# A hybrid decoder layer on one core: delta-rule inverse on pairs of heads, attention masking in one operation, expert row lists built tile by tile

## The chip, the cores and the metric

One core of a Trainium2 chip runs the whole layer in one launch. The metric is the device time of one execution in microseconds, the median of several executions. All matrix products are fp32, most of the expert products are carried by pairs of rounded fp32 parts (fp32r).

## What is computed

The input is 512 tokens of width 1024, to which 16 learned meta tokens are prepended. One layer is computed:

```python
u  = rms_norm(h, norm_mix_w);  p = u @ w_in
o_a = sparse_index_attention(q, k, v, q_idx, k_idx, w_idx)   # 8 heads of 64, top-128 keys per query + 16 meta keys
o_b = gated_deltanet(qkv, z, beta, decay, ...)               # 4 heads of 128, chunked delta rule
h  = h + concat(o_a, o_b) @ w_out
h  = h + moe_ffn(rms_norm(h, norm_ffn_w), ...)               # top-4 of 32 experts, clamped SwiGLU
```

In the delta rule each chunk needs the inverse of a unit lower triangular matrix per head. Attention adds a mask of the selected keys to the scaled scores, takes the row's maximum off, and exponentiates. In the expert layer each token's four experts are chosen by the router's logits; an expert's rows are gathered in blocks of at most 128 ("items"), and its output, weighed by the gate, is added to the result, as is the gate-weighted down bias.

## The kernel before

The kernel writes out every engine's queue by hand, with semaphores between them; `own(...)` on VectorE signals a semaphore and by default waits for the instruction's own end. The stages run one after another. Times below are those of the profiled execution.

**Projections, convolution, index scores** (to 345 us) are outside the change, apart from a seventh small load of weight rows. 

**Delta rule** (345 to 573 us, VectorE loop at line 992, ScalarE at 611, TensorE at 1399, GpSimd at 441). Five chunks, the first of 16 rows and the others of 128. For a chunk, `head_products` (four heads, three products each), `head_decays`, ScalarE's `decays` (four exponentials) and `head_matrix` make the matrix `F_A`; GpSimd cuts it into one masked matrix `F_E` per level (line 448) as soon as `f_A` is signalled. `start_inverse` makes the first inverse `F_D`, a transpose and `transposed_inverse` its transpose `F_Dt`. Then come the levels (6, or 3 in the first chunk). In each, TensorE computes Y = E x Dt for all four heads (line 1414), ScalarE copies Y out of PSUM (line 615), TensorE multiplies it to the updates of D (line 1419) and of Dt (line 1420), and VectorE subtracts them (lines 1008, 1009). Everything else of the chunk before and the chunk after hangs between the levels: `head_rest` (level 1), `residual`, `feed` (2), `new_state` (3), `head_decays` (4), `head_matrix` (5), `outputs` (6) on VectorE; `key_state`, `new_values`, `outputs_and_state`, `head_products` on TensorE, and `rest_products` at the last level. VectorE also runs one of the 48 top-k steps (lines 864 and 865) in each level from 2 on.

**Attention** (573 to 713 us; lines 1050, 1441, 627). 32 heads-by-block, q = 8 j + head, with 128 queries each. TensorE computes the scores of head q + 2, two products, one against the 16 meta keys (line 1447) and one against the real keys (line 1448), then transposes the probabilities of q and multiplies q - 1 by the values. VectorE scales the meta scores (1053), scales and masks the real ones (1055), takes the maximum (1057) and negates it (1058); ScalarE exponentiates (630). The 28 remaining top-k steps stand between the heads, two in each of four heads of the third block.

**Output projection and router** (714 to 807 us; lines 1486 to 1517, 1088 to 1107). SyncE loads the router weights after attention (line 385), and TensorE waits for them before its first transpose (line 1484). For each of four tiles: transposes, 32 instructions of projection (line 1498), `add_mixer`, the mean square on ScalarE, the square root, the normed rows `xraw` (line 1092, written to DRAM by GpSimd at 454), their transposes (1507), logits (1514), the four choices. The projection of tile t + 1 stands in the queue ahead of the router of tile t.

**Tables and down bias** (807 to 852 us). After the last choice: ranks and counts (lines 1522 and 1524), gate transposes (1529), the item code of all choices at once on VectorE (1120 to 1147), sixteen products that turn one-hot matrices into the row lists (1535), then eight products of gates and down bias (1542) that VectorE adds to h (1205). The gather of the first rows follows the lists; h goes to DRAM (477) after the last addition; TensorE transposes the gathered rows (1549) after it.

**Expert loop** (from 852.5 us; line 1590 on TensorE). One pass per item: 24 pieces of 512 KB of weights come through a ring of 12 on SyncE's queue, whose next fetch waits for the pass's first unsplit product (line 1563). Each pass ends in an indirect DMA that adds 128 rows to `acc` (line 495); the result is copied from `acc` at the end.

```python
                    dve.wait_ge(f_lvps, at + 1)
                    if lv != levels(c)[-1]:
                        own(V.tensor_tensor(F_D..., bank(5, n)..., ALU.subtract), wait=False)
                    own(V.tensor_tensor(F_Dt..., bank(6, n)..., ALU.subtract), f_lv)
                    dve.wait_ge(dve_step, counts[dve_step.num])
```

## Time and profile before

| what | value |
|---|---|
| time of the runs, median (lowest to highest of 3) | 2111.54 us (2111.53 to 2115.37) |
| time of the profiled execution | 2112.56 us |
| its span, first to last instruction | 2110.8 us |
| mean granted TensorE clock | 0.900 of full |
| TensorE, VectorE, ScalarE, GpSimd busy | 90%, 69%, 50%, 13% |
| HBM read | 466.62 MB |

The shares are averages over stages with different limits. They have to be read stage by stage, beside the clock that TensorE was granted there: 1.00 is 2.4 GHz and 0.50 is 1.2 GHz. A TensorE that is busy at 0.50 does half as much.

### The profile page before, as it was taken

What the parts mean: (1) busy time and instruction counts of PE and PEld (TensorE: products, weight loads), DVE (VectorE), ACT (ScalarE), POOL (GpSimd) and SP (SyncE); (2) the same over time, 40 slices, a digit from 0 to 9 for tenths busy, and PEclk for the clock granted to TensorE, in tenths of its full rate; (3) what the DMA queues carried; (4) which work ended last, traced back from release to release, by engine and by line L of the source; (5) the groups of instructions that cost most, each with busy time, mean ns of one, the idle gap of its engine ahead of it and who ended that gap; (6) DMA issues with size and microseconds to landing.
All of it is one profiled execution on the core that took longest, in us unless ns stands there. A gap on an engine that the chain in (4) does not pass through costs nothing.

```text
span 2110.8 us, 26916 instructions
## 1 busy us (share of the span) xinstructions
PE 1899.8 (90%) x7975; PEld 1397.2 (66%) x7975; DVE 1453.4 (69%) x2008; ACT 1057.4 (50%) x1396; POOL 266.6 (13%) x284
## 2 busy tenths in 40 slices
PE   5997865676699996999999999999999999999996
PEld 4853332566676544677777777777777777777775
DVE  3323344576576225788888888888888888888885
ACT  2211103111133111567777676776777767777674
POOL 0000000131000000111211112121121211212111
PEclk9998875877755695899999999999999999999998
DMA  8100001000000300899999999999999999999998
GB/s 303 61 1 0 0 12 68 1 1 21 1 1 0 135 30 20 295 351 377 341 379 361 358 377 344 378 357 362 376 344 378 354 368 376 345 378 348 372 375 310
DMA packets 139964, 488.69 MB, mean 232 GB/s; under 512 B 16778, under 2 KB 17876, under 8 KB 139700
## 3 DMA queue, kind: packets, MB, share of 16 engines
q1 hardware_dynamic: 128608, 447.09, 55.9%
q0 software_dynamic: 11200, 41.05, 7.2%
q8 instruction: 23, 0.38, 0.1%
q14 instruction: 17, 0.14, 0.0%
q10 hardware_dynamic: 116, 0.03, 0.0%
HBM read 466.62 MB, written 24.64 MB: 233 GB/s over the span
## 4 chain that ended last, share of the span: by engine, by line
PE 51%; DMA 21%; DVE 15%; ACT 4%; SPq 4%; issue 4%; DVEq 0%; POOL 0%; ACTq 0%; POOLq 0%
DMA ring<-in_w_down 18%; PE psum L1575 5%; PE psum L1577 5%; PE psum L1287 5%; PE psum L1576 5%; DVE w_lo L1169 4%; PE psum L1256 4%; SPq L406 4%; PE psum L1563 3%; PE psum L1498 3%; DMA ring<-in_w_gate_up 2%; PE psum L1448 2%; ACT w_hi L673 2%; PE psum L1466 1%; PE psum L1303 1%
## 5 line engine op out<-in xcount | busy, mean ns | idle before, releaser
L1169 DVE TENSOR_TENSOR w_lo<-ring,w_hi 128x1024 fp32r<-128x1024 f32 x698 | 822.6, 1222 | 191.5 <-ACT w_hi L673 186.8
L673 ACT ACTIVATE w_hi<-ring 128x1024 fp32r<-128x1024 f32 x698 | 715.8, 1055 | 153.2 <-DMA ring<-in_w_gate_up 69.8
L1575 PE MATMUL psum<-w_hi,xe_hi 128*128 128x512 f32 x924 | 390.4, 423 | 0.0
L1577 PE MATMUL psum<-w_hi,xe_lo 128*128 128x512 f32 x924 | 361.5, 391 | 0.0
L1576 PE MATMUL psum<-w_lo,xe_hi 128*128 128x512 f32 x924 | 360.8, 390 | 0.0
L1575 PEld LDWEIGHTS psum<-w_hi,xe_hi 128*128 128x128 f32 x924 | 174.0, 188 | 49.6 <-issue 14.8
L1576 PEld LDWEIGHTS psum<-w_lo,xe_hi 128*128 128x128 f32 x924 | 173.8, 188 | 49.5 <-issue 16.1
L1575 PE MATMUL psum<-w_hi,actT_hi 128*128 128x512 f32 x462 | 201.6, 436 | 0.5
L1577 PEld LDWEIGHTS psum<-w_hi,xe_lo 128*128 128x128 f32 x924 | 173.5, 188 | 37.3
L1576 PE MATMUL psum<-w_lo,actT_hi 128*128 128x512 f32 x462 | 182.8, 396 | 0.0
L1577 PE MATMUL psum<-w_hi,actT_lo 128*128 128x512 f32 x462 | 182.2, 394 | 0.0
L466 POOL CAST sel<-kc 128x128 fp32r (+1 forms) x68 | 28.1, 414 | 841.2 <-ACT y L699 841.2
L1563 PE MATMUL psum<-ring,xe 128*128 128x512 f32 x264 | 125.6, 598 | 0.0
L1575 PEld LDWEIGHTS psum<-w_hi,actT_hi 128*128 128x128 f32 x462 | 86.9, 188 | 32.6 <-issue 12.7
L1287 PE MATMUL psum<-ring,r 128*128 128x512 f32 (+3 forms) x288 | 105.2, 525 | 0.5 <-PE psum L1256 0.5
L1576 PEld LDWEIGHTS psum<-w_lo,actT_hi 128*128 128x128 f32 x462 | 87.0, 188 | 24.4 <-issue 7.9
L1577 PEld LDWEIGHTS psum<-w_hi,actT_lo 128*128 128x128 f32 x462 | 86.7, 188 | 20.9
L448 POOL TENSOR_TENSOR ring<-ring,kc 128x512 f32<-128x512 f32 (+1 forms) x27 | 35.0, 1328 | 482.9 <-DVE small L921 482.9
L678 ACT ACTIVATE r<-r 128x512 f32<-128x512 f32 x66 | 41.6, 631 | 94.9 <-DVE r L1177 94.9
L1256 PE MATMUL psum<-r,ring 128*128 128x264 f32 x384 | 87.7, 388 | 1.3 <-DVE r L768 1.3
L1287 PEld LDWEIGHTS psum<-ring,r 128*128 128x128 f32 (+1 forms) x288 | 50.6, 179 | 55.2 <-issue 47.4
L1256 PEld LDWEIGHTS psum<-r,ring 128*128 128x128 f32 x384 | 72.3, 190 | 13.4 <-DVE r L768 1.5
(337 smaller groups left out, 2499.8 us busy)
## 6 DMA issues: line engine op xcount, KB each, us to landing
ring<-in_w_gate_up SPq DMA_DIRECT2D x540, 512.0 KB, 9.8
ring<-in_w_down SPq DMA_DIRECT2D x264, 512.0 KB, 10.3
ring<-in_w_in SPq DMA_DIRECT2D x6, 2048.0 KB, 19.9
ring<-in_w_out SPq DMA_DIRECT2D x2, 2048.0 KB, 10.5
h<-in_x SPq DMA_DIRECT2D x4, 512.0 KB, 9.2
xs<-r POOLq DMA_DIRECT2D x4, 512.0 KB, 2.9
acc<-h POOLq DMA_DIRECT2D x4, 512.0 KB, 4.3
out<-acc SPq DMA_DIRECT2D x4, 512.0 KB, 5.7
```

What stands on the lines that cost most here:

```text
L406: sp.dma_start(raw_piece(n), expert_piece(e, n)).then_inc(raw_in[n % RAWS], 16)
L673: A(w_hi[s % RING][:, :], raw_piece(n), ACT.Copy).then_inc(w_hi_ready, 1)
L678: A(sg[:, c], gm[:, c], ACT.Sigmoid, scale=ALPHA).then_inc(sg_ready, 1)
L1169: V.tensor_tensor(w_lo[s % RING][:, :], raw_piece(split_piece_number(s)), f32(w_hi[s % RING][:, :]), ALU.subtract)\
L1256: i = M(ps[4 + 2 * (m % 2) + half][:, 0:264], w_group(s)[:, k, P * (m % 4):P * (m % 4) + P], uT[:, k, 264 * half:264 * half + 264], start= ...
L1287: i = M(ps[b][0:n, c0:c1], uT[:, k, at:at + n], w[:, k, c0:c1], start=(k == 0), stop=(k == KD - 1))
L1448: M(ps[q % 2][:, 0:P * (j + 1)], lhs, kT[rows, hh // 2, META:META + P * (j + 1)], start=True, stop=True)\
L1498: i = M(ps[2 + half][:, :], oT[:, k, :], w_group(4 + half)[:, k, :], start=(k == 0), stop=(k == KD - 1))
L1563: ins = M(ps[n // 8 * 2 + half][:, :], lhs, raw_piece(n)[:, 512 * half:512 * half + 512], start=(n == 16), stop=False)
L1575: M(o, hi[:, kk], wh[:, c], start=False, stop=False)
L1576: M(o, hi[:, kk], wl[:, c], start=False, stop=False)
L1577: ins = M(o, lo[:, kk], wh[:, c], start=False, stop=(k == 7))
```

## The change

Four places change; the body of the expert loop does not.

1. **Delta rule.** The four heads are worked in two pairs. Y of a pair goes to its own bank (5 or 7), ScalarE copies it alone, the update of the transposed inverse is multiplied and subtracted first, pair by pair, in the same bank, and the next level's Y of a pair waits for its own pair alone. The update of the plain inverse comes last, in bank 6. The top-k step stands behind the updates. `residual` moves to level 2 behind them, `new_state` to 4, `head_decays` and `outputs` to 5, `head_matrix` to the last level, TensorE's work likewise by one level.
2. **Attention.** The masks are laid out with the meta keys beside the real ones, so one `tensor_tensor_reduce` reads all scores, adds the mask, scales by -1/8 and gives the row's minimum; ScalarE exponentiates with scale -1. For the first three blocks one product computes meta and real scores; the last block keeps two.
3. **Router.** The norm weight is folded into the router weights (VectorE, once), so the transposes read h, and the logits are scaled by the row's factor afterwards. The wait for the weights moves from TensorE's first transpose to the first logits. Ranks, running sums (`before`) and the one-hot lists of the 32 first blocks are computed tile by tile.
4. **Tables.** The index list of the first 32 items is done before the overflow items and the gates; the down bias is multiplied in two halves, ScalarE copies it over h, and GpSimd adds it to `acc` by accumulating DMAs, after h itself was written there during the router stage.

```diff
@@ VectorE, delta levels
-                    if lv == 1:
-                        head_rest(c)
-                    elif c:
-                        if lv == 6:
-                            outputs(c - 1)
-                        top_k(steps)
-                        steps += 1
-                    dve.wait_ge(f_lvps, at + 1)
...
+                    for g in range(2):
+                        dve.wait_ge(f_Dtps, 2 * levels_before(c, lv) + g + 1)
+                        Dt = F_Dt[c % 2][0:n, pair(g), 0:n]
+                        own(V.tensor_tensor(Dt, Dt, Dt_bank(g, n), ALU.subtract), f_Dt, wait=False)
+                    if lv != levels(c)[-1]:
+                        dve.wait_ge(f_Dps, full_updates(c, lv) + 1)
+                        own(V.tensor_tensor(F_D[0:n, :, 0:n], F_D[0:n, :, 0:n], bank(6, n)[:, :, 0:n], ALU.subtract), f_Dd, wait=False)
+
+                    if c and lv > 1:
+                        top_k(steps)
+                        steps += 1
+                    if lv == 1:
+                        head_rest(c)
...
@@ ScalarE
-                    act_e.wait_ge(f_lvps, lv_count(c) + 2 * lv)
-                    A(F_Y[0:n, :, 0:n], heads(ps[7][0:n, :])[:, :, 0:n], ACT.Copy).then_inc(f_Y, 1)
+                    for g in range(2):
+                        act_e.wait_ge(f_Yps, 2 * levels_before(c, lv) + g + 1)
+                        A(F_Y[0:n, pair(g), 0:n], Y_bank(g, n), ACT.Copy).then_inc(f_Y, 1)
...
@@ TensorE
+                    for g in range(2):
+                        pe.wait_ge(f_Dt, transposed_updates(c, lv) - (1 - g if lv > 1 else 0))
+                        for b in range(2):
+                            i = M(Y_bank(g, n)[:, b, :], F_E[lv][0:n, 2 * g + b, 0:n], F_Dt[c % 2][0:n, 2 * g + b, 0:n], start=True, stop=True)
+                        i.then_inc(f_Yps, 1)
+                    pe.wait_ge(f_Dd, full_updates(c, lv))
+                    for g in range(2):
+                        pe.wait_ge(f_Y, 2 * levels_before(c, lv) + g + 1)
+                        for b in range(2):
+                            i = M(Dt_bank(g, n)[:, b, :], F_D[0:n, 2 * g + b, 0:n], F_Y[0:n, 2 * g + b, 0:n], start=True, stop=True)
+                        i.then_inc(f_Dtps, 1)
+                    if not last:
+                        for hh in range(BH):
+                            i = M(ps[6][0:n, P * hh:P * hh + n], F_Y[0:n, hh, 0:n], F_D[0:n, hh, 0:n], start=True, stop=True)
+                        i.then_inc(f_Dps, 1)
@@ attention
-                    own(V.tensor_scalar(pr[:, 0:META], ps[5 + q % 2][:, 0:META], AD ** -0.5, None, ALU.mult))
-                    mask = konst_at(K_ADD) if j == 0 else isc[:, j - 1, 0:P * (j + 1)]
-                    own(V.scalar_tensor_tensor(out=pr[:, META:w], in0=ps[q % 2][:, 0:P * (j + 1)], scalar=AD ** -0.5, in1=mask,
-                                               op0=ALU.mult, op1=ALU.add))
-                    own(V.tensor_reduce(mx8[:, 0:1], pr[:, 0:w], AX.X, ALU.max))
-                    own(V.tensor_scalar(qmax[:, hh:hh + 1], mx8[:, 0:1], -1.0, None, ALU.mult), a_msk)
+                    own(V.tensor_tensor_reduce(prob[q % 3][:, 0:w], psum[:, 1024 * (q % 2):1024 * (q % 2) + w], visible[j], -AD ** -0.5, 3.0e38,
+                                               ALU.add, ALU.min, qmax[:, hh:hh + 1]), a_msk, wait=False)
...
-                M(ps[5 + q % 2][:, 0:META], lhs, kT[rows, hh // 2, 0:META], start=True, stop=True)
-                M(ps[q % 2][:, 0:P * (j + 1)], lhs, kT[rows, hh // 2, META:META + P * (j + 1)], start=True, stop=True)\
-                    .then_inc(a_sc, 1)
+                at = 1024 * (q % 2)
+                if j < NT - 1:
+                    M(psum[:, at:at + META + P * (j + 1)], lhs, kT[rows, hh // 2, 0:META + P * (j + 1)], start=True, stop=True).then_inc(a_sc, 1)
...
@@ router, TensorE
-            pe.wait_ge(wr_in, 16)
...
-                pe.wait_ge(g_xn, t + 1)
+                pe.wait_ge(g_h, t + 1)
                 for k in range(KD):
-                    i = TR(ps[4 + k // 4][:, P * (k % 4):P * (k % 4) + P], xraw[t][:, P * k:P * k + P], ident())
+                    i = TR(ps[4 + k // 4][:, P * (k % 4):P * (k % 4) + P], h_t[t][:, P * k:P * k + P], ident())
                     if k % 4 == 3:
                         i.then_inc(g_xT, 1)
+                if t:
+                    rank(t - 1)
                 pe.wait_ge(g_xTc, 2 * t + 2)
...
+                pe.wait_ge(g_wr, 1)
@@ tables, TensorE
+            rank(NT - 1)
+            M(ps[1][:, 0:NE], konst_at(K_ONE), before[:, NT - 1, :], start=True, stop=True).then_inc(g_rk, 1)
...
+                ins = M(ps[0][:, 0:NE], slot_hot[:, t, k, :], main_row[:, t, k, :], start=(q == 0), stop=(q == NT * TOPE - 1))
...
+            pe.wait_ge(gT_ready, 1)
...
+            bias_down(0)
+            bias_down(1)
+            pe.wait_ge(g_oh, NT + 1)
...
+                ins = M(ps[6][:, 0:ITEMS + OVER], slot_hot[:, t, k, :], late_row[:, t, k, :], start=(q == 0), stop=(q == NT * TOPE - 1))
...
-            pe.wait_ge(g_bd, 9)
             transpose_rows(0)
+            bias_down(2)
+            bias_down(3)
...
+            pe.wait_ge(bd_ready, NT)
@@ GpSimd
             for t in range(NT):
+                pool.wait_ge(g_h, t + 1)
+                pool.dma_start(acc[P * t:P * t + P, :], h_t[t]).then_inc(acc_init, 16)
                 pool.wait_ge(g_xn, t + 1)
...
+                pool.wait_ge(bd_ready, t + 1)
+                pool.dma_start(acc[P * t:P * t + P, :], h_t[t], accum_op=ALU.add).then_inc(acc_done, 16)
```

`place_choices(t)` is new on VectorE: it picks each choice's rank (operations over 4 x 32 columns), its slot in the block, the row number if the rank is below 128, and the one-hot slot matrix (512 wide). The late list (gates, overflow items) is one block of VectorE work between `table_ready` and `g_oh` 5.

## Rows read from the trace of the kernel before

**Rows 1.** Busy time by stage: stretch, us, then PE, PEld, DVE, ACT, POOL, PEclk, DMA share, GB/s
```profile
345.00:573.40 228.40, 148.71 (x1014) 135.63 (x1014) 136.34 (x357) 37.22 (x68) 36.00 (x29) 0.77 0.02 5
427.68:474.36 46.68, 32.30 (x223) 29.93 (x223) 33.16 (x78) 6.12 (x12) 12.24 (x9) 0.83 0.00 1
573.40:712.96 139.56, 135.87 (x456) 98.20 (x456) 92.74 (x236) 43.96 (x130) 0.00 (x0) 0.50 0.00 1
713.68:807.06 93.38, 80.72 (x256) 43.68 (x256) 20.69 (x55) 16.53 (x30) 2.17 (x4) 0.85 0.28 99
807.06:852.53 45.47, 30.58 (x88) 20.28 (x89) 31.18 (x73) 7.51 (x10) 5.07 (x8) 0.50 0.11 39
852.53:2110.80 1258.27, 1232.55 (x5214) 933.25 (x5214) 1043.90 (x1056) 889.19 (x1022) 219.18 (x231) 0.99 0.98 360
```
**Rows 2.** Chain of waits, one level of the second chunk: start, us, what
```profile
429.32 1.17 PE psum L1414 x8
...
430.51 0.61 ACT ring L615
...
431.16 0.49 PE psum L1419 x2
431.65 0.22 PE psum L1420 x2
...
433.32 0.69 DVE ring L1008
434.01 0.61 DVE ring L1009
...
434.66 1.17 PE psum L1414 x8
```
**Rows 3.** Chain of waits, later in that chunk
```profile
457.73 0.43 PE psum L1420 x2
...
470.98 1.67 DVE ring L926
```
**Rows 4.** Groups by line and shape, 345 to 573 us: busy us, mean ns
```profile
L864 DVE MAX8 small<-ring 128x8 f32<-128x256 f32 x16 | 6.9, 428 | 0.5
...
L958 DVE SCALAR_TENSOR_TENSOR ring<-psum,small,ring 128x128 f32<-128x128 f32 x16 | 4.5, 344 | 2.7 <-PE psum L1369 2.7
```
**Rows 5.** Timeline of TensorE in attention, first block: start, us
```profile
584.23 0.60 PE L1447 MATMUL psum<-r 64*128 64x16 f32 x2
584.68 0.77 PE L1448 MATMUL psum<-r 64*128 64x128 f32 x2
```
**Rows 6.** Chain of waits, score products of two heads, third block
```profile
643.89 1.47 PE psum L1448 x2
...
648.73 1.47 PE psum L1448 x2
```
**Rows 7.** Chain of waits, after attention: router weights, one projection
```profile
713.68 2.44 DMA r<-in_w_router
...
737.49 14.00 PE psum L1498 x32
```
**Rows 8.** Chain of waits, router of the last tile
```profile
799.34 1.30 DVE r L1092
...
803.33 3.63 PE psum L1514 x16
...
807.06 0.20 DVE r L1099
```
**Rows 9.** Chain of waits, tables, down bias, start of the loop
```profile
825.58 7.63 PE psum L1535 x32
833.21 13.96 PE psum L1542 x16
...
852.53 1.22 PE psum L1582 x2
```
**Rows 10.** DMA issues by line: count, median us to landing
```profile
acc<-y,acc_idx POOLq DMA_INDIRECT x33, 10.8
```

More of the change, by code:

```diff
@@ L25 @@
 RING = 7
-BDOWN = (1, 2, 3, 4, 5, 0, 1, 2)
 SPLITS = 21
@@ L279, in levels, with levels_before, full_updates, transposed_updates @@
             return range(1, 4 if c == 0 else LEVELS)
-        def lv_count(c):
-            return sum(1 + 2 * len(levels(b)) for b in range(c))
+        def levels_before(c, lv=1):
+            return sum(len(levels(b)) for b in range(c)) + lv - 1
+        def full_updates(c, lv=1):
+            return sum(len(levels(b)) - 1 for b in range(c)) + lv - 1
+        def transposed_updates(c, lv=1):
+            return 2 * levels_before(c, lv) + c + 1
+        def pair(g):
+            return slice(2 * g, 2 * g + 2)
+        def Y_bank(g, n):
+            return heads(ps[(5, 7)[g]][:, :])[0:n, 0:2, 0:n]
+        def Dt_bank(g, n):
+            return heads(ps[(5, 7)[g]][:, :])[0:n, 2:4, 0:n]
         F_GB, F_RK, F_DN, F_DT, F_A, F_D, F_Y, F_S, F_R, F_VN = [heads(a) for a in fs[0:10]]
@@ L320, in hybrid_layer @@
         gcol = r3[:, 6304:6305]
-        xraw = [r2[:, D * t:D * t + D] for t in range(NT)]
+        xraw = [r2[:, 0:D], r2[:, D:2 * D]]
         gT = r3[0:NE, 6784:7296]
@@ L470, in _ @@
             pool.wait_ge(index_ready, 1)
-            pool.wait_ge(xs_in, 16 * (NT + 2))
+            for t in range(NT):
+                pool.wait_ge(xs_in[t], 16)
+            pool.wait_ge(spare_in, 32)
             gather_rows()
@@ L1045, in normalize @@
                                 bc(qinv.unsqueeze(2), [P, AH, AD]), ALU.mult), a_on)
+            own(V.memset(always[0], 0.0), wait=False)
+            own(V.memset(always[1], 0.0), wait=False)
+            own(V.memset(always[2], 0.0))
             for j in range(NT):
@@ L1097, in _ @@
                     moe_constants()
+                if t >= 1:
+                    place_choices(t - 1)
                 dve.wait_ge(g_lg, t + 1)
-                own(V.tensor_tensor(lg[:, t, :], ps[6][:, 0:NE], br_w, ALU.add))
+                own(V.scalar_tensor_tensor(out=lg[:, t, :], in0=ps[6][:, 0:NE], scalar=st4[:, t:t + 1], in1=br_w, op0=ALU.mult,
+                                           op1=ALU.add))
                 own(V.max(mx8, lg[:, t, :]))
@@ L1105, in _ @@
                 own(V.tensor_reduce(selm[:, t, :], pick[:, t, :, :].rearrange("p k e -> p e k"), AX.X, ALU.add))
-                own(V.tensor_scalar(lg[:, t, :], lg[:, t, :], mx8[:, 0:1], None, ALU.subtract))
-                own(V.memset(mx8, 0.0), g_sel)
+                if t == 0:
+                    own(V.tensor_copy(before[:, 0, :], selm[:, 0, :]), g_sel)
+                else:
+                    own(V.tensor_tensor(before[:, t, :], before[:, t - 1, :], selm[:, t, :], ALU.add), g_sel)
+                own(V.tensor_scalar(lg[:, t, :], lg[:, t, :], mx8[:, 0:1], None, ALU.subtract), g_lsub)
+            place_choices(NT - 1)
+            dve.wait_ge(g_rk, NT + 1)
+            own(V.tensor_copy(cnt, ps[1][:, 0:NE]))
+            own(V.tensor_scalar(blocks, cnt, float(P), None, ALU.is_gt))
+            for b in range(2, NT):
+                own(V.scalar_tensor_tensor(out=blocks, in0=cnt, scalar=float(P * b), in1=blocks, op0=ALU.is_gt, op1=ALU.add))
+            own(V.tensor_tensor_scan(cum, konst_at(K_ONE, P, NE), blocks, 0.0, ALU.mult, ALU.add))
             dve.wait_ge(a_stat, 19)
@@ L1113, in _ @@
             own(V.tensor_tensor(lg, lg, bc(st2[:, 0:NT].unsqueeze(2), [P, NT, NE]), ALU.mult), g_gt)
-            dve.wait_ge(g_gtc, 1)
-            own(V.tensor_copy(gT, ps[0][0:NE, :]))
-            own(V.memset(mx8, 0.0), g_bd)
-            ranks = ps[7][:, 0:NT * NE].rearrange("p (t e) -> p t e", t=NT)
-            dve.wait_ge(g_rk, NT + 1)
-            own(V.tensor_copy(cnt, ps[7][:, 128:160]))
-            own(V.tensor_scalar(blocks, cnt, float(P), None, ALU.is_gt))
-            for b in range(2, NT):
-                own(V.scalar_tensor_tensor(out=blocks, in0=cnt, scalar=float(P * b), in1=blocks, op0=ALU.is_gt, op1=ALU.add))
@@ new lines, in _ @@
+            own(V.scalar_tensor_tensor(out=idx_tab[:, 0:NE], in0=ps[0][:, 0:NE], scalar=-1.0, in1=spare[:, 0:NE], op0=ALU.add,
+                                       op1=ALU.add), table_ready)
+            over = [OVER, NE]
+            ended = r3[:, 3840:4352].rearrange("p (i e) -> p i e", i=OVER)
+            own(V.tensor_tensor(ended, bc(cum.unsqueeze(1), [P] + over), bc(konst_at(K_IOTA, P, OVER).unsqueeze(2), [P] + over),
+                                ALU.is_le))
+            own(V.tensor_reduce(etab[:, NE:ITEMS], ended, AX.X, ALU.add))
@@ new lines, in _ @@
+            own(V.tensor_scalar(etab_i[:, NE:ITEMS], etab[:, NE:ITEMS], float(NE - 1), None, ALU.min))
+            own(V.tensor_copy(etab_i[:, 0:NE], konst_at(K_IOTA, P, NE)))
+            own(V.tensor_scalar(nitems_i[:, :], cum[:, NE - 1:NE], float(NE), None, ALU.add), items_ready)
+            every, last = [P, NT, TOPE, NE], [P, NT, TOPE, OVER]
+            own(V.tensor_tensor(picked, pick, bc(lg.unsqueeze(2), every), ALU.mult))
+            own(V.tensor_reduce(gate_k, picked, AX.X, ALU.add))
@@ L1499, in project_out, with rank @@
                     i.then_inc(g_ps, 1)
+            def rank(t):
+                pe.wait_ge(g_sel, t + 1)
+                o = ps[7][:, NE * t:NE * t + NE]
+                ins = M(o, konst_at(K_US), selm[:, t, :], start=True, stop=(t == 0))
+                if t:
+                    ins = M(o, konst_at(K_ONE), before[:, t - 1, :], start=False, stop=True)
+                ins.then_inc(g_rk, 1)
             project_out(0)
```

306 lines of the change are left out of this document (151 added, 155 removed).

## The prediction, made before the changed kernel ran

> **What bounds the kernel now.** I read the busy times by stage first, then the chain of waits inside each stage, then the timeline where a change needs one instruction's neighbours. The stages [rows 1] show where a gain can lie. The expert loop takes 1258.27 of 2110.8 us, with TensorE busy for 1232.55, clock 0.99 and the DMA engines at 0.98. The diff leaves its body alone, so it moves as a block. What is open is the 507 us from 345.00 to 852.53: the delta rule (228.40 us, clock 0.77, no engine busy beyond 0.65), attention (139.56 us, TensorE busy 135.87, clock 0.50), output projection and router (93.38 us), and routing tables with down bias (45.47 us, clock 0.50, again no engine full).
>
> In the delta rule one level is a closed loop [rows 2]: products Y from 429.32, ScalarE's copy from 430.51, eight products from 431.16, VectorE's two updates from 433.32 and 434.01, next Y at 434.66: 5.34 us in which TensorE, ScalarE and VectorE take turns. It is bound by latency, with VectorE 33.16 of 46.68 us busy in chunk 2 [rows 1]. Attention is different: TensorE is the bound, at the lower of its two levels, 1.2 GHz.
>
> **The delta rule.** An fp32 product of 128 columns costs 0.22 at the full clock [rows 2], 0.43 at half [rows 3]; four take 1.17, so 0.28 is the tail to the reader. A 512-wide update is 0.69, or 0.61 behind another [rows 2]; a 128-wide one is 0.34 [rows 4], so I take 0.42 for 256. ScalarE's copy of 512 is 0.61 [rows 2]; of half, between 0.3 and 0.61, taken as 0.38 since the elementwise part shrinks.
>
> New plain level: Y of pair 0 is ready at 0.45 + 0.28, the copy and its hand-overs end at 1.22, meanwhile Y of pair 1 runs. Then eight products, transposed ones first, 8 x 0.22 = 1.79. The next Y of pair 0 needs only its own pair's transposed update, done by then: period 3.0 against 5.34. VectorE needs 0.42 + 0.35 + 0.61 for updates and about 1.05 for a top-k step (the 0.43 of its maximum [rows 4], as much again for the replacement, and their hand-overs): 2.5. So a plain level would give 2.3. But few levels are plain. With the moved work VectorE or TensorE's queue sets them: level 1, updates and head_rest (about 3.6): 5.1; level 2, top-k, residual (1.2) and feed (1.0): 4.7; level 3, TensorE 3.0 + eight products for new values: 4.8; level 4, eight more products, and new_state (2.2) on VectorE: 4.8. Sum 19.4. Ahead of them transpose and transposed update: 1.6. From level 5 on the work is serial: TensorE 3.0 + twelve head products 2.7 + 0.3; VectorE's decays 2.7 (eight 128-wide operations that overlap, and three short ones); ScalarE's exponentials 1.3, behind which the copies of Y now queue, 0.6; level 6 products 0.7, updates 0.8, top-k 1.05; head_matrix 2.8; start_inverse 3.3. The last one counts 1.67 twice: GpSimd starts its masks with f_A, and an SBUF-only operation beside them took 1.67 instead of 0.70 [rows 3]. That is 19.3. The chunk comes to 40.3; its idle tail will still drop the clock, as the 0.83 of chunk 2 says it does now, for which I add 1.2: 41.5 against 46.68. **Gain 5 a chunk, 20 for four, 1 for the 16-row chunk: 21.** Bounds: 8 if the serial part grows and only pair overlap remains; 54 (4 x (46.68 - 33.16)) if VectorE were never idle, of which I hold no more than 32 possible with such a tail. GpSimd's wait for the previous chunk's Y is long past, so its queue holds up nobody.
>
> **Attention.** Four VectorE operations become one, ended by no wait. That is worth nothing by itself: TensorE's queue is full, and VectorE is 92.74 of 139.56 us busy [rows 1]. What counts is the score product: for queries 0 to 383 the meta keys no longer have a product of their own. It holds TensorE from 584.23 to 584.68, 0.45 [rows 5]; sixteen more columns in the other product cost 16/128 of the 0.43 pair, 0.05. Saved 0.40 for each of 24 heads: **9.5**. The last block keeps two products. The fused operation is not in the trace; nearest is a 512-wide update, 0.69 [rows 2]. Bounds 0.5 to twice that, 1.4; I take 0.7. At 1.4 it stays hidden: in the densest heads, of the third block, two top-k steps of about 1.45 (two passes of 512 columns each) and it make 4.3, under the 4.84 between their score products [rows 6] less 0.40. Bounds of the term 5 and 12.
>
> **Router.** The wait for the router weights leaves TensorE's path: the DMA row of 2.44 right after attention [rows 7] and its issue give **2.5**; behind it stand the projection's transposes, needed by all that follows. The weights are wanted by the first logits, two projections of 14.00 later [rows 7]; without that cover the same 2.5 would come back at the folding of the norm weight. For the last tile the transposes read h, no longer the normed rows: 1.30 on VectorE at 799.34 and the eight transposes leave the stretch to the logits at 803.33 [rows 8]. What comes next is late instead: ScalarE does the square root before its two copies, and VectorE must finish tile 2's selection first. Logits start near 800.8: **2.5** (bounds 1 and 4). Ranks, extra sums and place_choices for tiles 0 to 2 cost nothing, covered by the 14.00 of a projection; uncovered, place_choices would cost 2.5 each. The new writes of h to acc, four on GpSimd's queue ahead of the xs writes, lie under the same cover.
>
> **Tables.** Count from the first router operation, now 807.06 [rows 8]; the loop starts 45.5 later [rows 9]. New, with small VectorE operations at 0.20 and 512-wide ones at 0.70: selection to g_sel 1.95; rank and count products 3 x 0.43, then sixteen main-list products 6.9 (the old ones: 7.63 for sixteen with their tail [rows 9]) and tail: 10.5. VectorE's place_choices, 2.5, hides under the first twelve. Index 0.45, then the late list, five 512-wide operations and some fourteen short ones, 8.5: 19.6. Meanwhile TensorE does gate transposes, waits for ScalarE's gT copy, and four of eight bias products at 1.75 (13.96/8 [rows 9]): 19.1. Late-list products 6.9: 26.5. The gather, begun near 12, is in. Row transposes 1.8, last four bias products 7.0, ScalarE's copy 1.1: **36.8, gain 8.7**. VectorE's splits and late tables and GpSimd's four adding writes lie beside it. Bounds 2 (index list late) and 18 (this at full clock; it stood at 0.50 [rows 1]).
>
> **Sum.** 21 + 9.5 + 2.5 + 2.5 + 8.7 = 44.2. The profiled execution took 2112.56 (span 2110.8, 1.76 around it): 2068.4. It is 1.0 above the median of 2111.54, so I predict **2067.4**.
>
> **The rivals.**
> - **Attention at the full clock.** Score products are now longer and closer together. For it: the stage before will be denser. Against: 139.56 us at 0.50 with TensorE 97% busy, and the last block's queue, the one with the longest products, is unchanged and ran at half throughout. If it came, pairs of 0.43 become 0.22; the remaining 130 us would halve but for VectorE's top-k heads: about 55 less, 2012. The Trainium skill, "TensorE: Matmul & The Clock Gate", section "Why this matters for your kernels", says that keeping TensorE busy without a break gives the full clock; by that rule the stage should already have it, and the trace disagrees. 6%.
> - **The delta rule stays serial.** Exponentials behind top-k and decays, copies of Y behind exponentials: the tail eats what pairs give. For it: VectorE's load does not fall. Gain 8 instead of 21: 2080. 13%.
> - **Slower: the adding writes hold up the first expert's output.** acc gets its bias by four accumulating DMAs, issued last one as the loop begins; ScalarE's first y, and behind it TensorE's next down projection, wait for all of them. Nearest: the adding scatter, 10.8 issue to landing [rows 10]. They have about 35 us. Only beyond 35 does it cost, and only beyond 35 + 44 = 79 us is the kernel slower; landing after 90 costs 55 against the 44.2 gained, 2122. Against: 79 is seven times the row. 2%.
> - **The change does nothing measurable:** the freed time is waited out at the loop's DMA queue. But the queue restarts on the first plain product of the loop, so it moves too. 2111, 2%.
>
> **How the numbers follow.** Forecast 77%. Its own bounds, not all at one end, give a gain of 31 to 63. The range takes in the serial rival: 2047 to 2083; outside lie the clock rival, the last two and some 8% of the forecast's tails. A measurement here can tell about 0.2%, 4 us. Faster 0.96, same 0.02, slower 0.02.
>
> **What would show it.** Delta chunks near 41.5 with Y of pair 0 3 us apart only where VectorE has no extra; attention with one score group instead of two in three blocks of four, periods 0.4 shorter, clock still 0.50; no wait for in_w_router; logits of tile 3 before the normed rows are needed; loop start 37 us after the last router group, waiting on TensorE's products and not on the gather; loop length 1258. Wrong if the loop's length changes by more than 5, if attention's clock leaves 0.50, or if the fused operation takes over 4 us.

## The result, and the profile after

The changed kernel takes **2060.94 us** (median of 4 runs, 2060.60 to 2063.40), the kernel before beside it 2112.75 us (4 runs, 2111.53 to 2115.37). The ratio is 0.9756, with a 95% interval of 0.9739 to 0.9773: 2.4% faster, 51.8 us. The prediction was 2067.4 us with a range of 2047 to 2083. The profiled execution took 2061.21 us, its span is 2059.4 us.

Busy time by stage of the kernel after, with the columns of [rows 1]. The stages are cut at the same events, with one exception named below:

```profile
344.60:547.24 202.64, 136.32 (x1010) 126.33 (x1010) 130.71 (x384) 41.26 (x95) 35.28 (x29) 0.79 0.02 6
424.51:464.36 39.85, 29.38 (x225) 27.75 (x223) 29.98 (x84) 7.04 (x18) 8.69 (x8) 0.88 0.00 1
547.24:675.66 128.42, 126.01 (x412) 90.61 (x412) 63.99 (x174) 39.16 (x130) 0.00 (x0) 0.50 0.00 1
675.66:763.57 87.91, 80.04 (x266) 44.37 (x266) 29.25 (x80) 16.31 (x30) 4.77 (x8) 0.89 0.36 129
763.57:801.59 38.02, 32.24 (x98) 21.93 (x99) 22.22 (x58) 11.60 (x14) 6.31 (x8) 0.50 0.31 56
801.59:2059.40 1257.81, 1232.70 (x5214) 933.05 (x5214) 1043.68 (x1056) 888.76 (x1023) 185.91 (x231) 0.99 0.98 360
```

Against [rows 1] the delta rule lost 25.8 us (228.40 to 202.64), attention 11.1 (139.56 to 128.42), projection and router 6.2 (from attention's end at 712.96 to 807.06, 94.10, to 87.91), the tables 7.5 (45.47 to 38.02), the loop 0.5, which is nothing. With 0.4 ahead of them, in code that is the same in both, that is the 51.4 us by which the span shrank. The exception is the border between delta rule and attention. VectorE's first instruction behind the delta rule's outputs (line 1027 before, 1078 after) starts at 574.08 before and at 547.24 after, while [rows 1] cut at 573.40. Cut at that instruction in both, the delta rule lost 26.4 us (229.08 to 202.64) and attention 10.5 (138.88 to 128.42). The second row is chunk 2: 39.85 us for 46.68, TensorE's mean clock 0.88 for 0.83, VectorE's busy time 29.98 for 33.16. Of these 6.8 us, 3.9 are idle time of TensorE that went away; 2.9 are its busy time (29.38 for 32.30), for the same products at a higher mean clock.

TensorE's timeline for that chunk, levels 1 to 3 (start, us, line, tile, shape, count, where x8 are four products of two passes each; in brackets the idle time ahead and who ended it; L1480 are the products Y, L1486 the transposed and L1490 the full update, L1438 the products of `key_state`). Levels 1 to 5 start at the lines L1480, and levels 1 to 4 take 3.10, 5.31, 4.82 and 4.82 us, where one of before took 5.34 [rows 2]:

```profile
424.51 0.60 PE L1472 MATMUL psum<-kc,ring 128*128 128x128 f32 x4
426.06 1.13 PE L1480 MATMUL psum<-ring 128*128 128x128 f32 x8 [0.94 <-POOL ring L477]
427.30 1.13 PE L1486 MATMUL psum<-ring 128*128 128x128 f32 x8
428.27 1.06 PE L1490 MATMUL psum<-ring 128*128 128x128 f32 x8
429.16 1.06 PE L1480 MATMUL psum<-ring 128*128 128x128 f32 x8
...
433.50 1.13 PE L1438 MATMUL psum<-ring,r 128*128 128x128 f32 x8 [1.14 <-DVE small L999]
434.47 1.06 PE L1480 MATMUL psum<-ring 128*128 128x128 f32 x8
...
439.29 1.06 PE L1480 MATMUL psum<-ring 128*128 128x128 f32 x8
...
444.11 1.06 PE L1480 MATMUL psum<-ring 128*128 128x128 f32 x8
```

In level 1 nothing stands between the three groups any more: the copy of one pair lies under the products of the other. In level 2 TensorE waits 1.14 us for the end of `head_rest`, a small VectorE instruction that signals it:

```profile
433.29 0.07 DVE L999 MEMSET small<- 128x8 f32 x1
```

The products of `key_state` (L1438) write the PSUM bank that `head_rest` reads, and the next level's Y stands behind them in TensorE's queue. The residual comes later, from 435.64 on VectorE, and TensorE doesn't stand still for it. In level 3 the 20 products fill 4.82 us by themselves.

The end of the same chunk is different. TensorE stands still twice, and the busy times in windows of 4 us (columns as above, the clock third from the end) show its clock there:

```profile
449.97 1.14 PE L1480 MATMUL psum<-ring 128*128 128x128 f32 x8
454.70 1.88 PE L1486 MATMUL psum<-ring 128*128 128x128 f32 x8 [3.60 <-ACT ring L652]
460.78 0.80 PE L1425 MATMUL psum<-r 128*128 128x128 f32 x2 [4.20 <-DVE small L972]
...
464.36 0.98 PE L1472 MATMUL psum<-kc,ring 128*128 128x128 f32 x4
466.28 1.13 PE L1480 MATMUL psum<-ring 128*128 128x128 f32 x8 [0.94 <-DVE ring L983]
...
469.39 1.06 PE L1480 MATMUL psum<-ring 128*128 128x128 f32 x8
```

```profile
452.00:456.00 4.00, 1.30 (x7) 1.33 (x8) 3.30 (x10) 2.00 (x6) 0.00 (x0) 0.86 0.00 0
456.00:460.00 4.00, 0.58 (x3) 0.28 (x2) 3.50 (x11) 0.00 (x0) 0.00 (x0) 0.50 0.00 0
460.00:464.00 4.00, 3.22 (x15) 3.22 (x16) 3.00 (x6) 0.00 (x0) 3.19 (x2) 0.50 0.00 0
464.00:468.00 4.00, 2.94 (x19) 2.49 (x18) 0.69 (x1) 0.77 (x2) 4.00 (x5) 0.86 0.00 0
```

Behind the gap of 3.60 us the granted clock falls to 0.50, the lower of the two levels, 1.2 GHz (from 455 on, in windows of 1 us); it is back at 2.4 GHz only behind 465, after the transposes and products from 460.78 on. The last products of the chunk run at half speed.

### The profile page after: what moved, and what is told of

The parts are those of the page before. It is cut to its first block, busy times and chain, and to the rows that moved or that the text cites. A ratio compares the mean times of both kernels' runs of the same rounds, so it can differ in the third digit from the quotient of the medians.

```text
span 2059.4 us, 26896 instructions
## 1 busy us (share of the span) xinstructions
PE 1878.2 (91%) x7947; PEld 1382.1 (67%) x7947; DVE 1417.7 (69%) x1984; ACT 1060.1 (51%) x1428; POOL 236.5 (11%) x288
## 4 chain that ended last, share of the span: by engine, by line
PE 51%; DMA 21%; DVE 14%; issue 4%; SPq 4%; ACT 4%; POOL 0%; DVEq 0%; ACTq 0%; POOLq 0%
DMA ring<-in_w_down 19%; PE psum L1660 5%; PE psum L1356 5%; PE psum L1662 5%; PE psum L1661 5%; DVE w_lo L1241 4%; PE psum L1325 4%; SPq L435 4%; PE psum L1648 3%; PE psum L1570 3%; ACT w_hi L710 2%; PE psum L1539 2%; DMA ring<-in_w_gate_up 1%; PE psum L1372 1%; PE psum L1634 1%
## 6 DMA issues: line engine op xcount, KB each, us to landing
ring<-in_w_out SPq DMA_DIRECT2D x2, 2048.0 KB, 10.6
```

## The experiments

Each kernel was timed beside the kernel before; medians in us. The kernel before took 2112.75 to 2114.37 us in these groups of runs, so the ratios compare two kernels better than their times do; 0.001 is 2.1 us. For the delta rule I also give the stretch of the four chunks of 128 rows, from the first transpose of chunk 1 to attention's first score product, because what runs ahead of it is the same code in all and yet began chunk 0 anywhere from 363.4 to 366.2 us.

| kernel | time | ratio to before, 95% | stretch, its clock |
|---|---|---|---|
| before | 2112.75 | | 186.3, 0.82 |
| after | 2060.94 | 0.9739 to 0.9773 | 160.2, 0.86 |
| pairs undone | 2083.95 | 0.9831 to 0.9870 | 179.4, 0.83 |
| order undone | 2069.81 | 0.9764 to 0.9803 | 165.8, 0.87 |
| both undone | 2099.48 | 0.9917 to 0.9950 | 196.9, 0.80 |
| top-k ahead | 2065.86 | 0.9755 to 0.9788 | 163.5, 0.86 |
| masks one step later | 2062.27 | 0.9746 to 0.9773 | 160.3, 0.86 |
| products earlier | 2066.25 | 0.9765 to 0.9791 | 164.2, 0.81 |
| masks and products | 2062.34 | 0.9748 to 0.9775 | 161.1, 0.83 |
| both, and filled | 2055.40 | 0.9707 to 0.9739 | 151.3, 0.97 |

**The pairs undone.** Y of all four heads in bank 5, the transposed update in bank 7, subtracted in one instruction; a VectorE memset of 0.07 us gives the second signal. ScalarE's part of the edit:

```diff
-                    for g in range(2):
-                        act_e.wait_ge(f_Yps, 2 * levels_before(c, lv) + g + 1)
-                        A(F_Y[0:n, pair(g), 0:n], Y_bank(g, n), ACT.Copy).then_inc(f_Y, 1)
+                    act_e.wait_ge(f_Yps, 2 * levels_before(c, lv) + 2)
+                    A(F_Y[0:n, :, 0:n], heads(ps[5][0:n, :])[:, :, 0:n], ACT.Copy).then_inc(f_Y, 2)
...
```

> The changed kernel with the pairs undone: ScalarE copies the first products of all four heads in one instruction, VectorE takes the transposed update of all four in one, and TensorE waits for both; the order (transposed update first) stays. Theory, the pairs carry about half of the delta rule's gain because TensorE works on one pair while the other is copied or subtracted: each of the 27 levels gets 0.5 to 0.8 us longer, 14 to 20 us in all, 2075 to 2081 us. Rival, the order alone made the gain and the second half of the products hid the copy already: under 4 us, below 2065 us.

It took 2083.95 us, 23 more (20 by the ratios), and the stretch is 19.2 longer. TensorE's timeline of chunk 2 in this kernel, level 3 into level 4 (L1479 is Y, L1485 the transposed update):

```profile
447.85 1.06 PE L1479 MATMUL psum<-ring 128*128 128x128 f32 x8
449.75 1.13 PE L1485 MATMUL psum<-ring 128*128 128x128 f32 x8 [0.84 <-ACT ring L651]
...
453.39 1.06 PE L1479 MATMUL psum<-ring 128*128 128x128 f32 x8
```

The wait of 0.84 us for ScalarE's copy is back in each level, and a level takes 5.54 us for 4.82. The theory holds, at the upper end of its 14 to 20. But not all of it is the wait. Busy times of chunks 2 and 3 in this kernel:

```profile
434.07:480.58 46.51, 32.78 (x223) 30.88 (x223) 29.59 (x84) 6.12 (x12) 8.29 (x7) 0.79 0.00 1
480.58:523.32 42.74, 29.06 (x225) 27.27 (x224) 29.59 (x84) 6.11 (x12) 8.41 (x7) 0.90 0.00 1
```

Chunk 3 is granted the clock that it has in the kernel after (0.90 for 0.89) and takes 3.2 us more (42.74 for 39.56). Chunks 1 and 2 take 7.7 and 6.7 more, at 0.75 for 0.80 and 0.79 for 0.88. In level 1 of chunk 2 the eight passes of Y take 2.04 us for 1.13, and the level takes 6.43 for 3.10. So pairs save both the waits and clock that the waits lose; no run holds the clock while it undoes the pairs.

**The order undone.** The full update is multiplied and subtracted first:

```diff
-                    for g in range(2):
...
-                        i.then_inc(f_Dtps, 1)
                     if not last:
                         for hh in range(BH):
+                            pe.wait_ge(f_Y, 2 * levels_before(c, lv) + hh // 2 + 1)
                             i = M(ps[6][0:n, P * hh:P * hh + n], F_Y[0:n, hh, 0:n], F_D[0:n, hh, 0:n], start=True, stop=True)
                         i.then_inc(f_Dps, 1)
+                    for g in range(2):
...
+                        i.then_inc(f_Dtps, 1)
```

> The changed kernel with the order undone: TensorE multiplies the full update of four heads ahead of the two transposed pairs, VectorE subtracts it first; the pairs stay. Theory, the transposed update is what the next level's first product waits for, and four products of 0.22 us and one subtraction of 0.69 us now stand ahead of it, in part beside the recurrence's products: 0.5 to 1.2 us in each of 22 levels, 11 to 26 us, 2072 to 2087 us. Rival, the levels with 20 products are bound by TensorE's own work, which is the same in either order: under 5 us.

It took 2069.81 us, 8.9 more (6 by the ratios) and 5.6 in the stretch: above the rival's 5, under the theory's 11. Where a level has no other products the next Y is late (Y groups at 430.82 and 435.39 in chunk 2, 4.57 us apart for 3.10). Level 2 gives 0.6 of that back (4.69 for 5.31), because its wait for `head_rest` is 0.36 us for 1.14. Levels 3 and 4, with 20 products each, take 4.89 and 4.82 for 4.82, as the rival had it. The rest of the 1.8 us by which the chunk grew, from 39.85 to 41.63, lies ahead of level 1 (0.45, the transposes at the lower clock) and behind level 4 (0.4). Both were partly right.

**Both undone.** The two edits together.

> The changed kernel with both the pairs and the order undone: one copy and one transposed subtraction for four heads, the full update multiplied and subtracted first. With the pairs alone undone the time was 2083.95 us, with the order alone undone 2069.81 us. Theory, the two gains overlap, since without pairs TensorE stands still for the copy in either order: the order undone as well costs at most 5 us more, 2084 to 2089 us. Rival, they are independent and add up: 9 us more, 2093 us or above.

2099.48 us. The theory's overlap falls. The rival's "or above" takes the time in, but a plain sum doesn't explain it: alone the two cost 19.2 and 5.6 us of the stretch, together 36.7. TensorE's timeline of chunk 2 shows the first levels:

```profile
441.90 2.05 PE L1486 MATMUL psum<-ring 128*128 128x128 f32 x8 [0.84 <-ACT ring L651]
...
447.25 1.13 PE L1480 MATMUL psum<-ring 128*128 128x128 f32 x8 [1.59 <-DVE small L1054]
449.22 1.86 PE L1486 MATMUL psum<-ring 128*128 128x128 f32 x8 [0.84 <-ACT ring L651]
```

Now TensorE also waits 1.59 us for VectorE's subtractions, and the transposed products of level 2 (449.22) still take 1.86 us, where in the kernel after they take the 1.13 of the full clock (mean of chunk 2: 0.77 for 0.88): the gaps cost a second time. The kernel is 10.6 us slower in the stretch than the one before. What is left of the change in it, the recurrence one level later and top-k behind the updates, may pay only with pairs; no run separates these.

**Top-k ahead of the subtractions.** The two lines moved:

```diff
+                    if c and lv > 1:
+                        top_k(steps)
+                        steps += 1
                     for g in range(2):
                         dve.wait_ge(f_Dtps, 2 * levels_before(c, lv) + g + 1)
```

> The changed kernel with the top-k step of a level put back ahead of the transposed subtractions, where the kernel before had it. Theory, VectorE idles about 2 us ahead of them and the step of 0.9 us fits: within 2 us of 2061. Rival, with pairs the first subtraction is wanted earlier and the step holds it up in the levels of chunks 1 to 4: 0.3 to 0.9 us in each of 20, 6 to 18 us, 2067 to 2079 us.

2065.86 us, 4.9 more (3 by the ratios), between the two. Levels 1 and 2 of chunk 2 together start 8.88 us before level 3 for 8.41, as VectorE takes top-k between head_rest and the subtraction, but the two inner chunks took 39.59 and 39.51 us against 39.85 and 39.56. The 3.2 us in the stretch come from the first and the last of its four chunks (41.32 us for 39.86, 43.05 for 40.97), and the cause is not settled.

**The masks one step later.** GpSimd waits for the started inverse:

```diff
-                pool.wait_ge(f_A, c + 1)
+                pool.wait_ge(f_init, c + 1)
```

> The changed kernel with GpSimd's masks of a chunk started one step later, when VectorE has finished the two instructions that start the inverse, so that the second of them takes 0.69 us and not 1.64. Theory, TensorE's key and value transposes at the chunk's end set the start of the next chunk, not VectorE: within 1 us of 2061. Rival, as the prediction had it, VectorE's second instruction stands on the path at its longer time: 0.95 us in each of four chunks, 4 us faster, 2057 us.

2062.27 us, and the stretch is 160.3 us for 160.2, although both instructions now take 0.69 us. VectorE's time there is not on the path, and the prediction's reading of it falls.

**The query-key products earlier.** Four products moved ahead of a wait:

```diff
+                if c:
+                    pe.wait_ge(f_dd, c + 1)
+                    for hh in range(BH):
+                        M(ps[0][0:n, P * hh:P * hh + n], qkvT[:, 4 + hh, cols], qkvT[:, hh, cols], start=True, stop=True)
                 pe.wait_ge(f_A, c + 1)
                 for hh in range(BH):
-                    if c:
-                        M(ps[0][0:n, P * hh:P * hh + n], qkvT[:, 4 + hh, cols], qkvT[:, hh, cols], start=True, stop=True)
```

> The changed kernel with the four query-key products of the next chunk taken out of the end of the chunk and multiplied ahead of the wait for the head matrix, where TensorE idles about 4 us. Theory, the end of the chunk is set by TensorE's twelve products there: they become eight, and the next chunk's first transpose starts when VectorE is done, 1.2 us earlier in each of four chunks, 4 to 5 us faster, 2056 to 2057 us. Rival, VectorE sets the end and nothing moves: within 1 us of 2061.

2066.25 us: slower by 5.3, which neither had. Its timeline of TensorE at the end of that chunk:

```profile
458.89 2.05 PE L1488 MATMUL psum<-ring 128*128 128x128 f32 x8 [3.60 <-ACT ring L652]
...
465.15 0.48 PE L1428 MATMUL psum<-kc,r 128*128 128x128 f32 x1 [2.50 <-DVE small L972]
...
467.55 1.12 PE L1474 MATMUL psum<-kc,ring 128*128 128x128 f32 x4 [0.43 <-DVE ring L978]
469.61 2.05 PE L1482 MATMUL psum<-ring 128*128 128x128 f32 x8 [0.94 <-DVE ring L983]
...
474.62 1.06 PE L1482 MATMUL psum<-ring 128*128 128x128 f32 x8
```

The mechanism is there. From level 6's Y (454.16) to the next chunk's transpose (467.55) it takes 13.39 us, in the kernel after 14.39 (449.97 to 464.36): 1.0 earlier. But level 1 then takes 5.01 us for 3.11, because its products run at half speed. In the kernel after, TensorE works without a break from 460.78 to the end of the transposes and has its full clock when level 1 begins; here the same work is cut by waits of 2.50 and 0.43 us, ahead of the 0.94 that both have, and the clock is 0.50 up to 474 (windows of 1 us). Level 1 of chunk 2 was already so (5.28 us for 3.10), and the chunk from transpose to transpose takes 41.53 us for 39.85, although its end is shorter.

**Both edits.**

> Both of the last two edits together. Theory, whichever of the two engines is late there sets the end: VectorE alone gave nothing, TensorE alone 4 to 5 us up to the point where VectorE is late, and together 1.4 to 1.8 us in each of four chunks, 6 to 7 us faster, 2054 to 2055 us. Rival, GpSimd's masks are on the path of level 1 by now, and starting them 0.9 us later takes back what is won: 2057 to 2061 us.

2062.34 us, stretch 161.1: the rival's 2057 to 2061 is nearest, yet its reason is not what the trace shows. From level 6's Y of chunk 2 to the next transpose it takes 11.89 us for 14.39, but then level 1 of chunk 3 takes 5.31 for 3.11: its products run at half speed (2.05 us for 1.13), and the wait ahead of it is the 0.94 us of before, for VectorE and not for a mask.

**Both edits, and TensorE kept busy.** Products that nobody reads fill the two gaps:

```diff
+                    for r in range(24 if c == 1 else 16):
+                        M(ps[0][0:n, 0:n], qkvT[:, 4, cols], qkvT[:, 0, cols], start=True, stop=True)
                 pe.wait_ge(f_A, c + 1)
...
                     pe.wait_ge(f_Dd, full_updates(c, lv))
+                    if last and 0 < c < 4:
+                        for r in range(14):
+                            M(ps[6][0:n, 0:n], F_D[0:n, 0, 0:n], F_D[0:n, 0, 0:n], start=True, stop=True)
```

> The kernel with both edits of the chunk's end, and with products that nobody reads put where TensorE idles there: 14 between the last level's first products and its transposed update, 16 behind the query-key products (24 in front of the first chunk of 128). Theory, the granted clock falls to 0.50 there because TensorE idles 3.6 and 4.2 us, and comes back only in level 1; kept busy it stays at 1.00, and the last update, the transposes and level 1 take their full-speed times, 3 to 5 us less in each of four chunks: 12 to 20 us faster than without them, 2042 to 2050 us. Rival, the clock falls all the same and the added products, at twice their time, hold up the last update and the transposes by 2 to 3 us each: 15 to 25 us slower, 2077 to 2087 us. Between them, the clock stays and VectorE sets the end of the chunk: 2050 to 2057 us.

**2055.40 us, ratio 0.9723 (0.9707 to 0.9739): the fastest kernel of the study**, 5.5 us under the changed one by the medians (the two intervals touch, so take the size with care). It lies in the third expectation, 2050 to 2057. Its busy times by stretch, and TensorE's timeline at the same end of chunk:

```profile
448.00:452.00 4.00, 3.62 (x33) 3.43 (x32) 3.71 (x11) 2.00 (x6) 0.00 (x0) 1.00 0.00 0
452.00:456.00 4.00, 4.00 (x39) 4.00 (x38) 3.76 (x13) 0.00 (x0) 0.00 (x0) 1.00 0.00 0
```

```profile
445.98 1.14 PE L1484 MATMUL psum<-ring 128*128 128x128 f32 x8
446.95 3.29 PE L1489 MATMUL psum<-ring 128*128 128x128 f32 x28
...
457.44 0.66 PE L1476 MATMUL psum<-kc,ring 128*128 128x128 f32 x4 [0.32 <-DVE ring L978]
459.04 1.13 PE L1484 MATMUL psum<-ring 128*128 128x128 f32 x8 [0.94 <-DVE ring L983]
```

The clock stays at 1.00 through chunk 2 (chunk 4, with no fill at its end, has 0.88); Y of level 6 to the next transpose takes 11.46 us for 14.39, and the stretch 151.3 for 160.2. The Trainium skill, "TensorE: Matmul & The Clock Gate", section "Why this matters for your kernels", advises against gaps between bursts of products for this very reason, and here the trace agrees: 0.86 and 0.50 in the windows with gaps, 1.00 with them filled. Level 2 now waits 1.69 us for `head_rest`, for 1.14 (5.86 us for 5.31): its first small instruction takes 0.70 us for 0.16, since it now runs beside GpSimd's masks, which had ended before it in the kernel after. A part of the gain runs into VectorE and GpSimd. The loop begins 8.3 us earlier (793.3 for 801.6), but is 1260.7 us long for 1257.8; what takes back 2.9 us there, with the DMA engines at 0.98 as ever, was not settled.

**The wait for the router's weights put back**, ahead of the first projection:

```diff
+            pe.wait_ge(wr_in, 16)
             def project_out(t):
```

> The changed kernel with TensorE's wait for the router's weights ahead of the first output projection put back. Theory, their transfer starts only when attention's last output is normalized and takes 2.4 us, with nothing beside it: 2 to 3 us longer in the gap ahead of the first projection, 2063 to 2064 us. Rival, the gap is given back by idle time later in the router stage: the same time, though the gap in the trace is longer.

TensorE's first transpose behind attention, in the kernel after and in this one:

```profile
676.41 1.97 PE L1562 MATMUL psum<-kc,r 128*128 128x128 f32 x8 [0.85 <-DVE r L1095]
```

```profile
679.00 1.94 PE L1564 MATMUL psum<-kc,r 128*128 128x128 f32 x8 [4.00 <-DMA r<-in_w_router]
```

The gap grows from 0.85 to 4.00 us, and the loop begins at 803.2 for 801.6, with attention 0.6 earlier: 2.1 us net. The span is 2061.6 for 2059.4. The net is not the gap alone: the last projection takes 15.70 us for 14.00, the last eight passes of the down bias 3.88 for 7.13, and the issue time ahead of the loop 2.39 for 1.40. So the gap is shown, and what it costs in the end is not. The median of 2065.81 is 4.9 above (4 by the ratios), more than the trace of it explains.

**Attention, the order in the last block**, the 16 meta keys first:

```diff
-                    M(psum[:, at:at + SEQ], lhs, kT[rows, hh // 2, META:], start=True, stop=True)
-                    M(psum[:, at + SEQ:at + T], lhs, kT[rows, hh // 2, 0:META], start=True, stop=True).then_inc(a_sc, 1)
+                    M(psum[:, at + SEQ:at + T], lhs, kT[rows, hh // 2, 0:META], start=True, stop=True)
+                    M(psum[:, at:at + SEQ], lhs, kT[rows, hh // 2, META:], start=True, stop=True).then_inc(a_sc, 1)
```

> The changed kernel with the two score products of attention's last block in the order of before: the 16 meta keys first, then the 512 real ones. Theory, the order saved 0.19 us in each of eight heads (the head's period fell from 5.90 to 5.71 us though no product was dropped there): 1.5 us longer, 2062.5 us. Rival, the saving came from the fused masking or from the new layout in PSUM: no change, the period stays at 5.71.

Two heads of the last block in the timeline, kernel after and this one:

```profile
643.17 2.07 PE L1520 MATMUL psum<-r 64*128 64x512 f32 x2
645.04 0.44 PE L1521 MATMUL psum<-r 64*128 64x16 f32 x2
648.88 2.07 PE L1520 MATMUL psum<-r 64*128 64x512 f32 x2
```

```profile
643.50 0.60 PE L1520 MATMUL psum<-r 64*128 64x16 f32 x2
643.95 2.05 PE L1521 MATMUL psum<-r 64*128 64x512 f32 x2
649.41 0.60 PE L1520 MATMUL psum<-r 64*128 64x16 f32 x2
```

5.71 us from head to head becomes 5.91, and from the first score to the projection it is 135.8 us for 134.2. So the order is worth 0.2 a head. The median, 2061.12, doesn't show 1.5 us; that is below what the times can tell.

**Attention, the meta keys' product back** in the first three blocks:

```diff
-                    M(psum[:, at:at + META + P * (j + 1)], lhs, kT[rows, hh // 2, 0:META + P * (j + 1)], start=True, stop=True).then_inc(a_sc, 1)
+                    M(psum[:, at:at + META], lhs, kT[rows, hh // 2, 0:META], start=True, stop=True)
+                    M(psum[:, at + META:at + META + P * (j + 1)], lhs, kT[rows, hh // 2, META:META + P * (j + 1)], start=True, stop=True).then_inc(a_sc, 1)
```

> The changed kernel with the meta keys' scores of the first three blocks taken by a product of their own again, beside the same fused masking. Theory, TensorE sets attention's pace and the product that was dropped is the gain: 0.38 to 0.40 us in each of 24 heads, 9 to 10 us longer, 2070 to 2071 us. Rival, the fused instruction on VectorE, or the fewer waits, made the gain: under 3 us.

2068.81 us, 7.9 more; from the first score to the projection 142.4 us for 134.2. The theory holds at 0.34 a head instead of 0.38 to 0.40: TensorE sets the pace. The fused masking and the fewer waits can have given 0.7 us at most: from the first score to VectorE's last instruction of attention it takes 138.99 us here and 141.24 in the kernel before, and 1.5 of that is the order in the last block.

**The load of the item count ahead of the last wait:**

```diff
-            pe.wait_ge(bd_ready, NT)
             items = pe.value_load(nitems_i[0:1, 0:1], min_val=NE, max_val=ITEMS - 1)
+            pe.wait_ge(bd_ready, NT)
```

> The changed kernel with TensorE's load of the number of items moved ahead of its last wait before the expert loop, the one for ScalarE's four copies. Theory, the 1.40 us between that wait's end and the loop's first product, which the prediction left out, are mostly this load: 0.7 to 1.2 us faster, 2060 us. Rival, they are the loop's entry and the code behind it: no change.

The chain of waits of the kernel after, tables, and behind it the first product of the loop in this kernel's timeline:

```profile
783.20 7.09 PE psum L1627 x32
...
792.00 7.13 PE psum L1619 x8
799.16 1.03 ACT h L744
800.19 1.40 issue
801.59 1.22 PE psum L1667 x2
```

```profile
800.59 1.22 PE L1667 MATMUL psum<-bias,sel 128*128 128x512 f32 x2 [1.50 <-ACT h L744]
```

The product starts 1.0 us earlier and the span is 2058.6 for 2059.4; the 1.40 of issue are for the most part that load. The median, 2062.20, can't show it.

## Why the prediction was right, and where it was not

**Delta rule: 21 predicted, 26.2 measured** with the sixteen-row chunk (25.8 and 0.4 ahead; 26.4 and 0.4 by the border's own instruction). Bound by latency, freed by pairs: right, by the run without them, though a part of what pairs give is clock. Chunk 2 took 39.85 us for the predicted 41.5. The step that failed is level 1, costed at 5.1 as updates and head_rest on VectorE; it takes 3.10. Level 2's Y needs only the transposed updates, which VectorE does ahead of head_rest. The delay lands in level 2, where `key_state` waits for `head_rest`, and is smaller: 5.31 for 4.7. Levels 3 and 4 were to take 4.8, and do. The tail, 19.3 and 1.2 for the clock, is 20.3 (level 5's Y at 444.11 to 464.36), but one term stood on the wrong engine, and that the sum fits is in part luck. start_inverse was put on the path with 1.67 twice, 3.3 in all; its two instructions take 0.69 and 1.64, the second here:

```profile
461.49 1.64 DVE L978 TENSOR_TENSOR ring<-kc,ring 128x512 f32<-128x512 f32 x1
```

They end at 463.13, TensorE's twelve transposes and products, 3.58 us of them at half clock, only at 464.36. Moving GpSimd's masks away from the second gave nothing. The clock was costed as an addition of 1.2, taken from a mean; the filled kernel shows its size, beside the two other edits: the fills alone took 9.8 us off the stretch (161.1 to 151.3), 2.4 a chunk.

The gain of 5 a chunk was really 6.5 over four, 186.3 to 160.2. The 16-row chunk gave 0.4, not 1.

**Attention: 9.5 predicted, 11.1 measured (10.5 by the border's own instruction).** The dropped product was the mechanism, worth 8.2 (0.34 x 24 for 0.40 x 24). The last block, predicted unchanged, gave 1.5 by the order of its two products. That leaves 1.4 us, of which 0.7 are the place of the cut; no run isolates the other 0.7. The fused operation was taken at 0.7: it is 0.71 us at 528 columns, 0.31 at 144, and hidden. The clock stayed at 0.50 with TensorE 98% busy, so the rival of the full clock falls. Work without gaps went with the full clock at the filled chunk ends (1.00) and not here (0.50); why attention's dense queue gets the lower level is open.

**Router: 2.5 and 2.5 predicted, 6.2 measured.** The wait: 3.40 us of gap became 0.85, 2.55. The last tile: from the start of the third tile's logits to the start of the fourth's it was 8.86 us (794.47 to 803.33), and is 5.98 (753.86 to 759.84), 2.9. The rest, which I had not seen, is the first and third projections: 16.22 and 16.04 us for 17.00 and 16.79, both still begun at half clock. About 0.7 goes to rank products and what else lies between projections.

**Tables: 36.8 predicted, 38.02 measured.** Step by step from the first router operation, predicted and measured: main list 10.5 and 10.3, late list 19.6 and 19.6, its products 26.5 and 26.7, copy 36.8 and 36.6. What was left out is the 1.40 us of TensorE between the last wait and the first product. It stands on the path since its last wait is now for ScalarE's copy.

**Loop: unchanged**, 1257.81 for 1258.27. The four adding writes land in 5.2 us (median), far below the 35 us from which they would have cost, and that rival falls, as does the one of no effect. The serial rival (gain 8) falls with the stretch at 160.2. Four errors, 5.2, 1.6, 1.2 and -1.3 us, and 0.5 of the loop make up what the sum missed, 7.2 of 51.4: three of four on the same side. Most of it, 5.2, is the delta rule, whose levels 1 and 2 were costed at 9.8 us together and take 8.41 in chunk 2.

## What to carry to other kernels

Where three engines take turns on one chain, splitting the data into two halves that alternate takes away the waits; putting the product first that the next step needs then adds less. Cost a level by what the next level truly waits for, and not by all the work that stands in it. Shortening a stretch in which TensorE has gaps can cost more than it gives, by the clock of what follows; look at the granted clock in windows of a few microseconds, and where the gap can't be closed, products that nobody reads may pay. And when an edit changes both the waits and the clock behind them, compare a chunk in which the clock is the same.

## What the runs showed of the hardware

A gap of 3.60 us in TensorE's work was followed by a granted clock of 0.50. Where it fell was not the same each time: in the kernel after, the eight passes right behind the gap took 1.88 us for 1.13; with both edits of the chunk's end they took 1.18, and the eight behind them 1.92. In the kernel after, the products that run without a break from 460.78 to 465.3 stand before its return to 1.00. With a wait of 2.50 us among them it came back 4.4 us after the start of level 1 in one kernel and 5.3 us in the other, and these two, whose path is shorter, were slower (2066.25) and no faster (2062.34). Attention stood at 0.50 for 128 us at 98% busy. A product of 16 columns in front of one of 512 cost 0.2 us a head more than behind it, at half clock. A VectorE instruction of 512 columns on SBUF alone took 1.64 us beside GpSimd's masks, and 0.69 with the masks one step later; one of 4 columns took 0.70 beside them and 0.16 when they had ended.
